# First weights of six phases requested in the preceding phase of a two-block model

### What is the reference?

```python
# first block: mixer inputs, output projection, router and shared expert
qkv_x, z_x, ba_x, cf_x = split_mixer_inputs(modulate(rmsnorm(x, g_mix[l]), sh1, sc1) @ w_in[l])
x = x + gt1 * (heads_x @ w_out[l])
x = x + gt2 * moe_ffn(modulate(rmsnorm(x, g_ffn[l]), sh2, sc2), router_w[l], router_bias[l], ...)
# RWKV: xx is the centred shift of h; low rank weights w1, a1, then w2, a2
lerp = lambda j: h + xx * mu[j]
wpre = w0[:, None, None, :] + jnp.einsum('nbtr,nrd->nbtd', jnp.tanh(jnp.einsum('btd,ndr->nbtr', xw, w1)), w2)
# latent attention
p = h @ w_in
q_c, kv_c, k_pe, gate = jnp.split(p, [Q_LORA, Q_LORA + KV_LORA, Q_LORA + KV_LORA + QK_ROPE], axis=-1)
kv = (rmsnorm_2(kv_c, kv_norm_g) @ w_kvb).reshape(B, T, MLA_HEADS, QK_NOPE + V_HEAD)
d_x = (o * jax.nn.silu(g_x)) @ w_out
x = x + g_x * d_x
return rmsnorm_2(x, final_g)
```

### Which lines change?

`norm_turn` takes a function `ahead`, which SyncE runs in it. By it, four phases' first weights are requested in the `norm_turn` ahead of them: mixer inputs (three chunks), router (its weights, its bias and the shared expert's), RWKV heads, and the latents with their gate weights. The key and value weights of attention's first two pairs are requested in `mla_latents` and lie in the second row of `K.gate`; the first half of the last projection's weights is requested within attention, after the transposes of the last pair but one. Semaphores of such loads are made outside the two phases, and the consuming phase clears them. The probability buffer becomes a pool that holds the gate weights, the rotated weights, the rope products and `qc` until attention, and the last projection's weights after it.

```diff
-def phase(nc, names):
+def phase(nc, names, before=None):
-    with ExitStack() as held:
-        by_name = {n: held.enter_context(nc.semaphore(n)) for n in names.split()}
-        handles = list(by_name.values())
-        signals = by_name
+    with ExitStack() as own:
+        by_name = {n: own.enter_context(nc.semaphore(n)) for n in names.split()}
+        signals = {**by_name, **(before or {})}
+        handles = list(signals.values())
...
-def norm_turn(K, tiles, gain, shift, known=None):
+def norm_turn(K, tiles, gain, shift, known=None, ahead=None):
...
+        if ahead:
+            @block.sync
+            def _(sp):
+                ahead(sp)
...
+def load_mixer(K, I, sp, W, n):
+
+    off, cols = MIXER_LOADS[n]
+    w = I["w_in"][0].rearrange("(k p) n -> p k n", p=P)
+    sp.dma_start(K.wring[:, n % RING, :, 0:cols], w[:, :, off:off + cols]).then_inc(W[f"w_in{n % RING}"], 16)
...
-            for n, (off, cols) in enumerate(loads):
-                if n >= RING:
-
-                    sp.wait_ge(S["mm_x"], 4 * (n - RING + 1))
-                sp.dma_start(K.wring[:, n % RING, :, 0:cols], w[:, :, off:off + cols]).then_inc(w_in[n % RING], 16)
+            for n in range(RING, len(loads)):
+
+                sp.wait_ge(S["mm_x"], 4 * (n - RING + 1))
+                load_mixer(K, I, sp, W, n)
...
-            for n in range(2):
-                sp.dma_start(wb[:, n, :, :], w.rearrange("(k p) n -> p k n", p=P)[:, :, n * 512:(n + 1) * 512])\
-                    .then_inc(w_in[n], 16)
+            for n in range(1 if final else 0, 2):
+                load_out(w, sp, L, wb, n)
...
+            norm_turn(K, range(JC, NT), K.mods[:, 1, 0, :, :], K.mods[:, 1, 1, :, :], K.inv,
+                      ahead=lambda sp: load_router(I, sp, R, rw, bias, Wb, shared))
+            router(K, I, wt, kept, R, rw, bias)
...
+def load_heads(I, sp, H, E, wr, w2):
+
+    for a, w in enumerate((I["rwkv_w1_2"], I["rwkv_a1_2"])):
+        for d in range(2):
+            sp.dma_start(low_rank_in(E)[:, a, :, d * LORA:(d + 1) * LORA], w[0, d].rearrange("(k p) r -> p k r", p=P))\
+                .then_inc(H["w1_in"], 16)
+    load_rk(I, sp, H, wr, w2, 0)
...
+def load_latents(I, sp, L, ws, wg):
+
+    w = I["mla_w_in_2"][0].rearrange("(k p) n -> p k n", p=P)
+    sp.dma_start(ws[:, :, :], w[:, :, 0:SMALL]).then_inc(L["w_in"], 16)
+    for h in range(2):
+        sp.dma_start(wg[:, h, :, :], w[:, :, SMALL + h * 512:SMALL + (h + 1) * 512]).then_inc(L[f"g_in{h}"], 16)
...
+        @block.sync
+        def _(sp):
+            for p in range(2):
+                load_values(K, I, sp, A, p)
...
-        Pm = buf("p", [P, 2, 8, TT])
+        Pm = pool_[:, 0:2 * 8 * TT].rearrange("p (s u t) -> p s u t", s=2, u=8)
...
+            sp.wait_ge(S["turned"], 2 * NT * (PAIRS - 1))
+            load_out(I["mla_w_out_2"][0], sp, L, out_weights(pool_), 0)
...
+        pool_ = sb("mla_pool", [P, 2 * 8 * TT])
+        L, A = held(nc, c, "wo_in0 wo_in1"), held(nc, c, "wkv_in0 wkv_in1")
...
+                ws = sb("ml_w", [P, KD, SMALL], c3)
+                N = held(nc, c3, "w_in g_in0 g_in1")
+                norm_turn(K, range(NT), K.mods[:, 0, 0, :, :], K.mods[:, 0, 1, :, :], K.inv,
+                          ahead=lambda sp: load_latents(I, sp, N, ws, gate_weights(pool_)))
```

More of the change, by code:

```diff
@@ L43, in sbuf, with held @@
     return nc.sbuf_tensor(f"{name}_{USED[name]}", shape, dtype)
+def held(nc, stack, names):
+    return {n: stack.enter_context(nc.semaphore("held_" + n)) for n in names.split()}
 @contextmanager
-def phase(nc, names):
-    with ExitStack() as held:
-        by_name = {n: held.enter_context(nc.semaphore(n)) for n in names.split()}
-        handles = list(by_name.values())
-        signals = by_name
+def phase(nc, names, before=None):
[3 more added lines that the diff above has]
+        handles = list(signals.values())
         with nc.Block(no_gpsimd_drain=True) as block:
@@ L415, in norm_turn @@
     with ExitStack() as c, phase(nc, names) as (block, S):
[L416 to L419, removed]
+        if known is None:
+            junk = c.enter_context(sbuf(nc, "norm_junk", [P, D], F32))
+            ssq, rms, inv = (c.enter_context(sbuf(nc, "norm_" + n, [P, NT], F32)) for n in ("ssq", "rms", "inv"))
         xn = c.enter_context(sbuf(nc, "norm_xn", [P, 2, D], F32))
@@ L488, with mixer_inputs @@
 UC, UX = TC + 2 * (TAPS // 2), TX + 2 * (TAPS // 2)
-def mixer_inputs(K, I, C, zT, cfa, cfs, ba):
+OFF_Z, OFF_BA = QKV, QKV + H1 * DK
+OFF_CF = OFF_BA + 16
+MIXER_LOADS = [(0, 512), (512, 512), (1024, 512), (OFF_Z, 512), (OFF_CF, 512), (OFF_CF + 512, 512), (OFF_BA, 16)]
+MIXER_SEMS = " ".join(f"w_in{i}" for i in range(RING))
+def load_mixer(K, I, sp, W, n):
+    off, cols = MIXER_LOADS[n]
+    w = I["w_in"][0].rearrange("(k p) n -> p k n", p=P)
+    sp.dma_start(K.wring[:, n % RING, :, 0:cols], w[:, :, off:off + cols]).then_inc(W[f"w_in{n % RING}"], 16)
+def mixer_inputs(K, I, C, zT, cfa, cfs, ba, W):
     nc = K.nc
[L496 to L500, removed]
+    loads = MIXER_LOADS
     names = ("pads mm_x mm_c qkv_out conv_x conv_c silu_done plain_out ba_turned ba_out "
-             + " ".join(f"w_in{i}" for i in range(RING)) + " tap_c tap_x")
+             + "tap_c tap_x")
     NU = 3
-    with ExitStack() as c, phase(nc, names) as (block, S):
+    with ExitStack() as c, phase(nc, names, W) as (block, S):
         w_in = (S["w_in0"], S["w_in1"], S["w_in2"])
@@ L1323, in _, with load_out, out_weights, output_projection @@
                         add_z(i + 1, d, high)
-def output_projection(K, srcT, w, gates, tiles, first_col, delta=None, final=None):
+def load_out(w, sp, L, wb, n):
+    sp.dma_start(wb[n], w.rearrange("(k p) n -> p k n", p=P)[:, :, n * 512:(n + 1) * 512]).then_inc(L[f"wo_in{n}"], 16)
+def out_weights(pool_):
+    return [pool_[:, n * 8 * TT:n * 8 * TT + KD * 512].rearrange("p (k n) -> p k n", k=KD) for n in range(2)]
+def output_projection(K, srcT, w, gates, tiles, first_col, L, wb, delta=None, final=None):
     nc = K.nc
-    with ExitStack() as c, phase(nc, "w_in0 w_in1 mm_done gated added sq_done v_step rms_done turned head_out g_in x_sq x_rms x_step normed stored") as (block, S):
-        wb = c.enter_context(sbuf(nc, "wo", [P, 2, KD, 512], F32))
+    with ExitStack() as c, phase(nc, "mm_done gated added sq_done v_step rms_done turned head_out g_in x_sq x_rms x_step normed stored", L) as (block, S):
         t = c.enter_context(sbuf(nc, "wo_gated", [P, 2, 512], F32))
-        w_in = (S["w_in0"], S["w_in1"])
+        w_in = (S["wo_in0"], S["wo_in1"])
         units = [(n, j) for n in range(2) for j in tiles]
@@ L1404, in _ @@
                     mm = pe.matmul(K.bank[u % 4][:, :], srcT[:, k, (j - first_col) * P:(j - first_col + 1) * P],
-                                   wb[:, n, k, :], start=(k == 0), stop=(k == KD - 1))
+                                   wb[n][:, k, :], start=(k == 0), stop=(k == KD - 1))
                 mm.then_inc(S["mm_done"], 1)
@@ L1474, in pick, with load_router, router @@
     step(dve.tensor_tensor(keep, keep, eq, ALU.add))
-def router(K, I, wt, kept, Wb, shared):
+def load_router(I, sp, R, rw, bias, Wb, shared):
+    sp.dma_start(rw[:, :, :], I["router_w"][0].rearrange("(k p) n -> p k n", p=P)).then_inc(R["in_done"], 16)
+    sp.dma_start(bias[:, :], I["router_bias"][0].partition_broadcast(P)).then_inc(R["in_done"], 16)
+    for w in range(3):
+        sp.dma_start(Wb[:, 0, w, :].rearrange("p (k n) -> p k n", n=(DE, DE, D)[w]),
+                     shared[w].rearrange("(k p) n -> p k n", p=P)).then_inc(R["sh_in"], 16)
+def router(K, I, wt, kept, R, rw, bias):
     nc = K.nc
-    with ExitStack() as c, phase(nc, "in_done sh_in mm_done sig_done v_step") as (block, S):
+    with ExitStack() as c, phase(nc, "mm_done sig_done v_step", R) as (block, S):
         buf = lambda name, shape: c.enter_context(sbuf(nc, "rt_" + name, shape, F32))
-        rw = buf("w", [P, KD, NE])
-        bias = buf("bias", [P, NE])
         kp = kept
@@ L1492, in _ @@
         def _(sp):
[L1493 to L1497, removed]
             sp.wait_ge(S["in_done"], 32)
@@ L2371, in mixture @@
         acc = spare[:, 0:JX * D].rearrange("p (j n) -> p j n", j=JX)
-        router(K, I, wt, kept, Wb, shared)
+        with ExitStack() as c2:
+            rw, bias = sb("rt_w", [P, KD, NE], F32, c2), sb("rt_bias", [P, NE], F32, c2)
+            R = held(nc, c2, "in_done sh_in")
+            norm_turn(K, range(JC, NT), K.mods[:, 1, 0, :, :], K.mods[:, 1, 1, :, :], K.inv,
+                      ahead=lambda sp: load_router(I, sp, R, rw, bias, Wb, shared))
+            router(K, I, wt, kept, R, rw, bias)
         dispatch(K, wt, kept, slot_of, w_of, extra, order, h_rows, slot_tokens, idx, to_row, Wb, src, acc)
@@ L2394, with low_rank_in, load_rk, rwkv_heads @@
 DECAY = float(2.718281828459045 ** -0.5)
-def rwkv_heads(K, I, rw, fm, lane_in, lane_out, Dg, bonus, tokens):
+HEADS_SEMS = "w1_in wr0 wr1 w20 w21"
+def low_rank_in(E):
```

(101 more changed lines are left out.)

### Where does the old version spend its time?

One profiled execution on the slowest core, in us unless ns is written; L12 is line 12 of the kernel. 1 busy time (PEld: TensorE's weight loads), 2 busy tenths in 40 slices (PEclk: granted clock), 3 DMA queues, 4 the chain that ended last, 5 costly groups with the idle time before them and its releaser, 6 DMA issues. The chain is left out here.

```text
span 3153.7 us, 48852 instructions
## 1 busy us (share of the span) xinstructions
PE 2582.1 (82%) x19547; PEld 1506.3 (48%) x19547; DVE 1396.9 (44%) x2825; ACT 696.8 (22%) x1316; POOL 498.1 (16%) x462
## 2 busy tenths in 40 slices
PE   5998862986699999993589999778888487979987
PEld 2553531964344444341245564367777234545553
DVE  1551566533411111113778778845554472034442
ACT  2110420111111111111335531122222112134430
POOL 0000141300311111110000000121111130025550
PEclk8999875997899999997799999889999798989999
DMA  5211501011589999996525554243432732011002
GB/s 189 93 54 33 182 7 27 8 54 45 186 341 394 387 414 405 387 374 240 195 67 137 157 146 167 79 112 104 119 101 78 303 144 88 6 34 21 14 1 87
DMA packets 329557, 471.37 MB, mean 149 GB/s; under 512 B 152079, under 2 KB 225731, under 8 KB 304629
## 3 DMA queue, kind: packets, MB, share of 16 engines
q1 hardware_dynamic: 297893, 367.53, 33.9%
q10 hardware_dynamic: 17568, 75.51, 6.1%
q0 software_dynamic: 13872, 25.21, 2.1%
HBM read 413.69 MB, written 76.60 MB: 155 GB/s over the span
## 5 line engine op out<-in xcount | busy, mean ns | idle before, releaser
L1827 PE MATMUL psum<-ex_w,hT 128*64 128x512 f32 (+1 forms) x1104 | 331.4, 621 | 25.2 <-DMA ex_w<-in_exp_w_up 23.4
L1827 PEld LDWEIGHTS psum<-ex_w,hT 128*64 128x64 f32 (+1 forms) x1104 | 125.2, 159 | 225.5 <-issue 223.3
L3845 POOL TENSOR_SCALAR at_p<-at_p,at_stats 128x768 f32<-128x768 f32 x64 | 140.3, 2206 | 269.8 <-DVE at_stats L3863 269.8
L537 PE MATMUL psum<-hT,weights 128*128 128x512 f32 x384 | 166.8, 592 | 0.0
L1843 PE MATMUL psum<-ex_w,slot_act_t 128*64 128x512 f32 (+1 forms) x552 | 163.4, 597 | 1.4 <-DVE slot_act_t L2063 1.4
L2063 DVE COPY slot_act_t<-psum 128x256 f32<-128x256 f32 x45 | 19.1, 424 | 326.4 <-PE psum L1835 326.4
L1812 POOL DMA_INDIRECT scratch_ys<-slot_out,slot_row x45 | 45.6, 1012 | 466.2 <-issue 402.5
L3046 PE MATMUL psum<-rs_r_ident,rs_b 64*32 64x96 f32 x1536 | 89.8, 260 | 34.6 <-DVE rs_k_ident L3182 20.2
L537 PEld LDWEIGHTS psum<-hT,weights 128*128 128x128 f32 x384 | 73.0, 190 | 86.7 <-issue 86.1
L2019 ACT ACTIVATE slot_silu<-psum 128x256 f32<-128x256 f32 x45 | 17.3, 385 | 398.6 <-PE psum L1827 398.6
L3743 PE MATMUL psum<-mla_kT,at_qT 128*128 128x512 f32 (+1 forms) x256 | 93.3, 489 | 2.6 <-DVE at_qT L3855 1.6
(11 more groups left out here) (559 smaller groups left out, 5159.1 us busy)
## 6 DMA issues: line engine op xcount, KB each, us to landing
ex_w<-in_exp_w_gate SPq DMA_DIRECT2D x64, 1024.0 KB, 10.8
ex_w<-in_exp_w_up SPq DMA_DIRECT2D x64, 1024.0 KB, 19.2
ex_w<-in_exp_w_down ACTq DMA_DIRECT2D x60, 1024.0 KB, 10.3
mod_ring<-in_w_mod SPq DMA_DIRECT2D x12, 2048.0 KB, 13.9
scratch_features<-tokens SPq DMA_DIRECT2D x96, 256.0 KB, 3.8
weights<-in_w_in SPq DMA_DIRECT2D x6, 2048.0 KB, 7.9
ex_w<-scratch_ys SPq DMA_DIRECT2D x8, 1536.0 KB, 15.2
ex_w<-in_mod_w SPq DMA_DIRECT2D x6, 2048.0 KB, 20.6
```

Source lines behind the costliest of these rows:

```text
L537: mm = pe.matmul(K.bank[2 * (f % 4)][:, :], K.wring[:, n % RING, k, m * P:(m + 1) * P], K.hT[:, k, TC:TT], start=(k == 0), stop=(k == KD - 1))
L1827: mm = pe.matmul(bank[at:at + n, :], XT[:, k, at:at + n], W[:, 0:2, k * DE:(k + 1) * DE], start=(k == 0), stop=(k == KD - 1))
L3845: pool.tensor_scalar(Pm[:, q % 2, u, :], Pm[:, q % 2, u, :], st[:, 3, u:u + 1], None, ALU.mult)\
```

### What were the times without the change?

| what | value |
| --- | --- |
| median of the runs | 3147.86 us (3147.27 to 3161.49) |
| the profiled execution's span | 3153.7 us |
| TensorE busy | 2582.1 us, 82% |
| VectorE busy | 1396.9 us, 44% |
| DMA, mean rate over the span | 149 GB/s |
| granted TensorE clock, 82 to 88 us, the mixer's first matmuls | 0.57 |
| the same, 88 to 95 us | 1.00 |
| the same, 2659 to 2664 us, the latents' first matmuls | 0.50 |
| the same, 2670 to 2700 us | 1.00 |
| the same, 3087.6 to 3091 us, the last projection's first matmuls | 0.51 |
| the same, 3095 to 3140 us | 1.00 |
| DMA share, 60 to 72 us, the first `norm_turn` | 0.00 |

### What happened to the run time?

Change in run time: -1.1%.

The changed kernel takes 3116.06 us (four runs, 3108.97 to 3121.19) against 3149.37 us for the kernel before beside it, a ratio of 0.9886 with a 95% interval of 0.986 to 0.9911. That is 33 us less by the medians and 36 by the ratio, between 28 and 44. Forecast were 3095 us, 3082 to 3113 us: the direction held, the size did not.

What follows compares the result with a forecast made beforehand. TensorE, busy 82% of the span, was taken as the bound, waiting at phase starts for late-requested weights. Waits 44.4 us plus clock 9, less about 1 for semaphores, gave net 52 us: 3095 us, range 3082 to 3113.

Steps and rivals of the forecast that it cites:

- the direction: Whole kernel: faster by over 0.5%, chance 0.94; within 0.5% 0.03, slower by over 0.5% 0.03.
- Step that failed, the size of the waits: First-weight waits: 39.4 us vanish at latents, last projection, mixer and router, plus 5 of 7.1 at attention; 44.4 us.
- Step that failed, the clock: After shorter gaps at router, mixer, latents and last projection, much runs at full clock: 9 us counted of 13.7.
- Small term that failed, the semaphores: At the last phase, semaphores no longer side by side are cleared one by one, costing about 1 us.
- Step that held, the heads: Removing the 9.4 us wait at the heads' low rank weights gains nothing; VectorE's interpolation ends at the same time.
- Rival that fell: Denser matmuls lower later stages' clock 3%, costing about 77 us, less 52 gained: 3173 us; chance 0.03 for slower.

### Why the direction was right and the size wrong

**The main cause of the measured gain** is that the first weights of five phases are there when the phase begins. TensorE's idle time ahead of its first matmul fell from 10.1 to 2.3 us at the mixer inputs, 7.0 to 2.5 at the router, 11.7 to 2.6 at the latents, 7.1 to 2.5 at attention and 10.6 to 3.0 at the last projection, 33.6 us in all. The kernel took 33 us less (interval 28 to 44). With the new buffers and semaphores kept and all requests put back, it took 3149.5 us against 3149.8, so the new places and semaphores are worth nothing measurable. With only the mixer's, the latents' and the last projection's requests early it took 24 us less, with only the router's, the heads' and attention's 8 us less, 32 us together. This is what the Trainium skill, DMA: Bandwidth & Descriptors, section on rules for kernel authors, advises: issue the DMA early, compute, and wait late. By that rule the trace agrees where compute covered the load, 33.6 us over five phases.

**Step that failed, the size of the waits.** The prediction took four of the waits nearly whole, 39.4 us, and 5 of the 7.1 us at attention, 44.4 us together. The same five measured 33.6 us, of which 1.4 us at attention came off with the requests put back too. The waits view counts from TensorE's own last instruction and puts all of the idle time down to the releaser that came last. In it lies a stretch that no load can shorten: at the mixer TensorE's last transpose ended at 71.8 us, ScalarE moved the tile out until 73.3 us, and the next phase's first matmul could start at 74.1 us. That is 2.3 to 3.0 us at each of five boundaries; it was visible before the change, as the mixer's request went out only at 74.24 us. The prediction itself spoke of gaps of 3 us that would remain, where it counted the clock, and did not take them off the waits.

**Step that failed, the clock.** The prediction counted 9 us, out of 13.7, for matmuls that would run at 2.4 GHz and not at 1.2 GHz after shorter gaps. The router, its largest term at up to 6.5 us, gained 1.0: its 64 matmuls took 13.9 us before, all at a granted clock of 0.50, and 12.95 us after, the first nine at 1.00 and the rest at 0.50. The latents' first 5 us stayed at 0.50. The last projection did start at 1.00 and gained 1.6 us more. The mixer depended on the execution: after the same gap of 2.35 us the first 4 us were granted 0.67 in the changed kernel and 1.00 in the one that kept only the mixer's, the latents' and the last projection's early requests, and the lead there grew by 8.6 and 10.3 us, 0.8 and 2.5 more than the wait that came off. At the latents and attention 0.2 and 0.4 us were lost in the first matmuls. In all about 3 us in the profiled execution, where 9 were counted. The price of the half clock was real: with 22 us of wide matmuls in front the router's matmuls took 7.2 us and not 13.9. But removing the wait for the weights did not keep the clock up: behind norm transposes and a hand-over of 2.5 us the full clock lasted 1.0 us in one execution and was absent from the start in another. The Trainium skill, TensorE: Matmul & The Clock Gate, Part 1, says that the throttled level is the default and activity releases it. The trace agrees for the wide matmuls, which began at 0.50 and brought the clock to 1.00. What keeps it at 0.50 through 12 to 14 us of gapless narrow matmuls stays open.

**Small term that failed, the semaphores.** The prediction set 1 us for semaphores of the last phase cleared one by one. They were cleared one by one before the change too: the trace has 16 such instructions at the end of both kernels, most of them about 60 ns apart, 1.3 us in all before and 0.9 after.

**Step that held, the heads.** The wait of 9.4 us for the low rank weights was called worth nothing, since the interpolation on VectorE sets the pace. The first matmul led by 3.3 us more, and 16 matmuls later the lead was that of before the phase, 12.2 us. VectorE made one block each 2.98 us in both kernels.

**Rival that fell.** Denser matmuls bringing the clock of later stages down was the way to a slower kernel. The mean granted clock was 0.905 before and 0.911 after.

Put together: 33.6 us of waits and about 3 us of clock is 36 us, where 52 were forecast, and the runs show 33 by the medians and 36 by the ratio. One profile would have misled here: the two profiled executions differ by 46 us, of which 9.7 lie in the RWKV scan. With every request put back the scan took 248.7 us too, against 261.2 in the profile before and 251.5 after, and with three of the requests early 259.1, so it follows neither the requests nor the buffers' places, and is not counted as a gain. The kernel before itself ranged from 3138.8 to 3161.8 us over 19 runs.

Open: at attention 1.4 us came off even with the requests put back, 1.1 of them because SyncE issued the four requests in 2.17 us and not in 3.29, for a reason that is not known. Why the mixer's clock differs between two executions with the same gap was not tried.

### What carries over to other kernels?

An idle stretch put down to a DMA is not the gain of an earlier request. Subtract what runs from the engine's last instruction to the issue of that request, here 2.3 to 3.0 us of eviction and phase change; then check whether another engine feeds the same instructions, and if it paces them, count zero. Count little for the clock behind a shortened gap: of 13.7 us at four places about 3 came, 1.6 of them at the last projection, where TensorE had been busy at 1.00 for 5.4 us at a stretch before the gap. That is one place, and no rule. When only one pair of profiles is at hand, set the n-th matmul of one beside the n-th of the other, and count only the steps at the places that the change touches.

### What did the runs show of the hardware?

- The same 64 gapless router matmuls (64 columns each) ran at a granted clock of 0.50 for all 13.9 us in the kernel before; at 1.00 for 1.0 us and then at 0.50 for 12 us in the kernel after; and, repeated four times behind 22 us of wide matmuls, at 1.00 for 28.7 us. Narrow matmuls kept a full clock behind wide ones, and in 12 to 14 us did not win one back.
- The same gap of 2.35 us at the mixer was followed by 0.67 in one execution and 1.00 in another.
- The early loads cost the first norm phase nothing: with a DMA share of 0.93 and 334 GB/s from 60 to 72 us (0.00 before), its last transposes still ended within 0.2 us of where they did.
